# Own tiles' norms from the gmlp's row sums, and other places for scaling, weight folds and decay terms

**Trace summary.** The page is one execution under the profiler, slowest core; times in us unless marked ns, Lnnn a source line. Parts: engine busy times, 40 slices in busy tenths (PEclk is TensorE's granted clock), DMA queues, the critical chain, the costliest instruction groups (busy, mean ns, idle before and its releaser), DMA issues.

```text
span 1219.2 us, 20651 instructions; the slowest of 8 cores (1213.7 to 1219.2 us)
## 1 busy us (share of the span) xinstructions
PE 1039.6 (85%) x7640; PEld 732.6 (60%) x7640; DVE 783.9 (64%) x1031; ACT 729.5 (60%) x1050; POOL 87.8 (7%) x128
## 2 busy tenths in 40 slices
PE   3664568888878776798899999999999999999995
PEld 1221233344333332376576668888888888888884
DVE  2899888989998999967467774343433334343432
ACT  3896869988978778976477774243323333242422
POOL 1001011222121110001010000000000000000000
PEclk9887878888887877999999999999999999999998
DMA  8657859758465767879879626010101010101000
GB/s 265 176 96 157 137 93 136 106 75 145 89 98 74 124 112 122 95 126 186 159 137 224 228 93 221 16 42 29 70 2 70 2 70 1 70 2 70 1 35 35
DMA packets 19074, 121.50 MB, mean 100 GB/s; under 512 B 2336, under 2 KB 2720, under 8 KB 11680
## 3 DMA queue, kind: packets, MB, share of 16 engines
q0 software_dynamic: 10944, 65.80, 33.6%
q1 hardware_dynamic: 8032, 54.39, 13.9%
HBM read 142.99 MB, written 42.99 MB: 153 GB/s over the span
## 4 chain that ended last, share of the span: by engine, by line
PE 58%; DVE 19%; issue 10%; ACT 10%; DMA 2%; DVEq 1%; ACTq 0%; SPq 0%; POOLq 0%
PE pmem L1058 13%; PE pmem L1040 13%; PE pmem L1043 13%; ACT mem L1081 9%; PE pmem L654 8%; DVE mem L1534 6%; DVE mem L1526 5%; DVE mem L1608 4%; PE pmem L939 3%; PE pmem L918 3%; PE pmem L799 2%; DVE mem L1530 2%; ACT L1081 1%; DMA mem<-xs 1%; DMA h1d<-mem 1%
## 5 line engine op out<-in xcount | busy, mean ns | idle before, releaser
L1081 ACT ACTIVATE mem<-pmem 128x512 f32<-128x512 f32 (+5 forms) x242 | 161.9, 688 | 341.7 <-PE pmem L1043 189.6
L1081 ACT ACTIVATE mem<-mem 128x512 f32<-128x512 f32 (+8 forms) x309 | 310.2, 1046 | 58.2 <-DVE mem L1526 37.4
L1534 DVE SCALAR_TENSOR_TENSOR mem<-mem 128x512 f32<-128x512 f32 (+4 forms) x408 | 255.9, 693 | 34.3 <-ACT mem L1081 34.2
L1081 ACT ACTIVATE mem<-pmem,mem 128x256 f32<-128x256 f32 (+1 forms) x352 | 182.4, 590 | 60.2 <-DVE mem L1530 25.6
L654 PE MATMUL pmem<-mem 128*128 128x512 bf16 x640 | 178.4, 443 | 35.9 <-DVE mem L1526 35.9
L1526 DVE TENSOR_TENSOR mem<-mem,pmem 128x512 bf16<-128x512 f32 (+1 forms) x96 | 69.5, 730 | 192.0 <-ACT mem L1081 192.0
L1526 DVE TENSOR_TENSOR mem<-mem 128x1024 f32<-128x1024 f32 (+3 forms) x101 | 160.2, 1596 | 45.4 <-ACT mem L1081 41.5
L1040 PE MATMUL pmem<-mem 128*128 128x256 bf16 x1408 | 182.5, 273 | 0.0
L1043 PE MATMUL pmem<-mem 128*128 128x256 bf16 x1408 | 182.5, 273 | 0.0
L654 PEld LDWEIGHTS pmem<-mem 128*128 128x128 bf16 x640 | 70.6, 112 | 142.8 <-issue 94.5
L1058 PE MATMUL pmem<-mem 128*128 128x256 bf16 x1408 | 155.8, 273 | 0.0
(11 more groups left out here) (90 smaller groups left out, 790.5 us busy)
## 6 DMA issues: line engine op xcount, KB each, us to landing
mem<-h1d SPq DMA_DIRECT2D x14, 1024.0 KB, 7.0
mem<-xs POOLq DMA_DIRECT2D x13, 1024.0 KB, 10.9
h1d<-mem POOLq DMA_DIRECT2D x8, 1024.0 KB, 11.6
outp<-mem SPq DMA_DIRECT2D x16, 512.0 KB, 3.0
mem<-xs SPq DMA_DIRECT2D x6, 1024.0 KB, 20.4
mem<-w_uvg SPq DMA_DIRECT2D x3, 2048.0 KB, 15.3
h1d<-mem SPq DMA_DIRECT2D x6, 1024.0 KB, 6.9
mem<-wdb POOLq DMA_DIRECT2D x2, 2816.0 KB, 13.8
```

The source lines that it names most:

```text
L1081: return e.activation(out=out, in_=in_, func=func, **kw)
L1534: return e.scalar_tensor_tensor(out=out, in0=a, scalar=s, in1=b, op0=op0, op1=op1)
```

**Timings so far.**

- median of 3 executions: 1222.61 us (1222.5 to 1224.34)
- profiled execution: 1220.7 us, span 1219.2 us (cores 1213.7 to 1219.2)
- busy over the span: PE 1039.6 us (85%), DVE 783.9 (64%), ACT 729.5 (60%), POOL 87.8 (7%)
- granted clock, by core: 0.919 to 0.922
- 50 to 100 us, of 50: PE 24.78, DVE 47.35, ACT 45.57
- 300 to 350 us, of 50: PE 37.34, DVE 47.52, ACT 46.94
- 400 to 450 us, of 50: PE 37.49, DVE 47.40, ACT 37.37; granted clock 0.73
- 550 to 600 us, of 50: PE 41.73, DVE 32.56, ACT 28.23; DMA engines 0.98 busy

**Computes.**

```python
def rms_norm(x, g):
    return x * lax.rsqrt(jnp.mean(x * x, axis=-1, keepdims=True) + EPS) * g

h = rms_norm(x, n_pre_mix)                       # (2, 8192, 1024)
zu, zv, xr, gr = split(h @ w_in, 4 x 512)        # u, v: gMLP; xr, gr: recurrence
v = layer_norm(gelu(zv), ln_v_g, ln_v_b)
y_g = gelu(zu) * (tril(w_s) @ v + b_s)           # per chunk of 128 positions, 4 heads
xc = causal_dwconv(xr, conv_w, conv_b)           # width 4
r = sigmoid(xc @ w_a + b_a); i = sigmoid(xc @ w_x + b_x)
log_a = -8 * r * softplus(-lam); a = exp(log_a)
b = sqrt(-expm1(2 * log_a)) * (i * xc)
h_t = a_t * h_(t-1) + b_t                        # scan over all positions
y_r = gelu(gr) * h_t
y = concat(rms_norm(y_g), rms_norm(y_r)) @ w_out
x = x + rms_norm(y)
# then cross-attention into 256 memory tokens, then SwiGLU (2816 wide), each
# between two rms_norms and added to x
```

**Modification.**

- Own tiles (`t >= N_PRE`): the square on DVE and the eight statistics matmuls are replaced. The gMLP's per-position reciprocal norms, which are now kept for all eight pieces, are spread into a row on all partitions by four f32 matmuls with a 128x128 identity (`own_norm`); ACT then copies the row instead of taking Ln and Exp. POOL makes the identity (`cmk`) once the causal mask in that buffer has been used.
- `g_scale` stands before the second eviction in iterations before the own tiles.
- The folds of `w_u`, `w_v` and half of `w_gr` go from DVE to ACT, one or two iterations later.
- `decay_sq` and the Ln of `gain` stand before the K eviction and the second half of `conv0`, the Exp behind it.
- The last FFN tile: PE sums the second half of the squares itself, and ACT takes one Ln of a constant ahead of the last evictions.

```diff
@@ -219,7 +219,7 @@
         browL, browR = ar.at(aw_end + 10240, [512], BF16), ar.at(aw_end + 11264, [512], BF16)
         junk, cmk = ar.at(aw_end + 12288, [512], BF16), ar.at(aw_end + 13312, [128], F32)
         assert aw_end + 13824 <= TOTAL - 128
-        gs, mv, rv = gst[:, 0:4], gst[:, 4:8], gst[:, 8:10]
+        gs, mv, rv = gst[:, 32:48], gst[:, 4:8], gst[:, 8:10]
         ysum, yr2, gbn = gst[:, 12:14], gst[:, 14:16], gst[:, 16:28]
 
         def V(col):
@@ -471,7 +471,7 @@
 
             def g_rstd(j):
                 e.wait_ge(g_sl, j + 1)
-                power(gs[:, 2 * (j % 2):2 * (j % 2) + 2], gs[:, 2 * (j % 2):2 * (j % 2) + 2], g_sr)
+                power(gs[:, 2 * j:2 * j + 2], gs[:, 2 * j:2 * j + 2], g_sr)
 
             def g_vrstd(j):
                 e.wait_ge(g_bn, 4 * j + 4)
@@ -554,6 +554,12 @@
                 if t == 4:
                     e.wait_ge(k_xn, KC)
                     xg_tile(0)
+                if t == 6:
+                    e.wait_ge(c_wsf, 1)
+                    e.memset(cmk, 1.0).then_inc(c_id, 1)
+                    e.wait_ge(c_id, 2)
+                    e.affine_select(out=cmk, in_=cmk, pattern=[[-1, 128]], compare_op=ALU.is_equal, fill=0.0, base=0,
+                                    channel_multiplier=1).then_inc(c_id, 1)
                 if t == 5:
                     xg_tile(1)
                 if t == 13:
@@ -647,6 +653,17 @@
                     ins = e.matmul(halves(ps[6]), lhsT=ones1024, rhs=chunk(sq, k), start=(k == 0), stop=(k == KC - 1))
                 ins.then_inc(l_st, 1)
 
+            def own_norm(t):
+
+                c0 = 4 * (t - N_PRE)
+                e.wait_ge(g_sr, 2 * (t - N_PRE) + 2)
+                e.wait_ge(c_id, 3)
+                single(6, l_rs, t + 1)
+                for q in range(4):
+                    ins = e.matmul(ps[6][:, q * 128:(q + 1) * 128], lhsT=gs[:, c0 + q:c0 + q + 1].to_broadcast([128, 128]),
+                                   rhs=cmk, start=True, stop=True)
+                ins.then_inc(l_st, 1)
+
             def proj2(p, w_, t, h):
                 for j in range(2):
                     c = 2 * h + j
@@ -830,8 +847,10 @@
                     k_values(kv(t - 1) - 2)
                 if j1 is not None:
                     g_uv(2 * j1)
-                if t < N_PRE:
+                if t + 2 < N_PRE:
                     stat(t + 2)
+                elif t < N_PRE:
+                    own_norm(t + 2)
                 if t == 1:
                     k_stat()
                 if j1 is not None:
@@ -855,7 +874,7 @@
                 if t != N_PRE:
                     gates(t + 1, 0)
                 if N_PRE <= t < NS - 2:
-                    stat(t + 2)
+                    own_norm(t + 2)
                 if t + 1 < N_PRE:
                     project(t + 2, 0)
                 if i == 1:
@@ -952,7 +971,7 @@
             o_out(3, 1)
             m_score(0)
             m_score(1)
-            e.wait_ge(l_ln, NS)
+            e.wait_ge(l_rs, NS)
             o_out(4, 0)
             o_pstat(3)
             o_out(4, 1)
@@ -1073,7 +1092,8 @@
                 if t + 1 < NFT:
                     f_stat(fsum[0:1], f_pd, t + 1)
                 f_down(t, 1)
-            f_stat(fsum[1:3], f_yd, 2 * NFT)
+            e.wait_ge(f_yd, 2 * NFT - 1)
+            f_stat([fsum[1]] + [fsq[:, k, :] for k in range(4, KC)], f_ys, 2 * NFT)
 
 
         def act_prog(e):
@@ -1097,7 +1117,10 @@
                     e.wait_ge(l_ev, 2 * t - 2)
                     if t - 2 >= N_PRE:
                         e.wait_ge(l_gev, 2 * (t - 2 - N_PRE) + 2)
-                scale_by_exp(rs[t % 2], ps[6], l_ln, t + 1, -0.5).then_inc(l_rs, 1)
+                if t < N_PRE:
+                    scale_by_exp(rs[t % 2], ps[6], l_ln, t + 1, -0.5).then_inc(l_rs, 1)
+                else:
+                    A(rs[t % 2], ps[6], AF.Copy).then_inc(l_rs, 1)
 
             def decay(t):
                 e.wait_ge(l_th, 4 * t + 4)
@@ -1116,11 +1139,13 @@
                     e.wait_ge(o_yr, t - N_PRE)
                 A(flat(tm), flat(thr[t % 2]), AF.Square).then_inc(l_cl, 1)
 
-            def gain(t):
-                e.wait_ge(l_cl, t + 1)
-                A(flat(tm), flat(tm), AF.Ln, scale=-CL, bias=1.0).then_inc(l_m, 1)
-                e.wait_ge(l_m, 2 * t + 1)
-                A(flat(tm), flat(tm), AF.Exp, scale=0.5, bias=LNH).then_inc(l_m, 1)
+            def gain(t, parts=(0, 1)):
+                if 0 in parts:
+                    e.wait_ge(l_cl, t + 1)
+                    A(flat(tm), flat(tm), AF.Ln, scale=-CL, bias=1.0).then_inc(l_m, 1)
+                if 1 in parts:
+                    e.wait_ge(l_m, 2 * t + 1)
+                    A(flat(tm), flat(tm), AF.Exp, scale=0.5, bias=LNH).then_inc(l_m, 1)
 
             def conv0(t, h):
                 if t >= 2:
@@ -1182,10 +1207,7 @@
 
             def g_mean(j):
                 e.wait_ge(g_st, j + 1)
-                if j >= 2:
-                    e.wait_ge(g_ge, 4 * (j - 1))
-                d = gs[:, 2 * (j % 2):2 * (j % 2) + 2]
-                A(d, ps[6][:, 0:2], AF.Copy).then_inc(g_sl, 1)
+                A(gs[:, 2 * j:2 * j + 2], ps[6][:, 0:2], AF.Copy).then_inc(g_sl, 1)
 
             def g_gelu(b):
                 e.wait_ge(l_u, lpos[("UV", b, 0)] + 1)
@@ -1194,7 +1216,7 @@
                     e.wait_ge(g_ln, b - 1)
                 if b >= 4:
                     e.wait_ge(g_yb, b - 3)
-                p, r = lpair("UV", b, 0), gs[:, b % 4:b % 4 + 1]
+                p, r = lpair("UV", b, 0), gs[:, b:b + 1]
                 A(gu[(b // 2) % 2][:, 512 * (b % 2):512 * (b % 2) + 512], p[:, 0:512], AF.Gelu_apprx_tanh, scale=r).then_inc(g_ge, 1)
                 A(gv[b % 2], p[:, 512:1024], AF.Gelu_apprx_tanh, scale=r).then_inc(g_ge, 1)
 
@@ -1262,6 +1284,12 @@
                     e.wait_ge(g_yb, 16)
                 scale_by_exp(prs, ps[7][:, 0:NM], o_pl, n + 1, -0.5).then_inc(o_pr, 1)
 
+            def fold(dst, stage, ready, done, ks=range(KC)):
+
+                e.wait_ge(ready, 16)
+                for k in ks:
+                    A(dst[:, k, :], stage[:, k, :], AF.Copy, scale=vecs[:, k:k + 1]).then_inc(done, 1)
+
             def cast_x(t, q):
 
                 e.wait_ge(l_xf[2 * t + q], 16)
@@ -1280,14 +1308,22 @@
                     if 0 <= t:
                         decay(t)
                     conv0(t + 1, 0)
+                    if t == 2:
+                        fold(w_u, wus, c_wus, c_fu)
+                    if t == 4:
+                        fold(w_v, wus, c_wvs, c_fv)
+                    if t == 10:
+                        fold(w_gr, wgs, c_wgs, c_wf, range(KC // 2, KC))
+                    if j1 is not None:
+                        g_mean(j1)
+                    if 0 <= t:
+                        decay_sq(t)
+                        gain(t, (0,))
                     if kv(t - 1) is not None:
                         k_evac(kv(t - 1))
-                    if j1 is not None:
-                        g_mean(j1)
                     conv0(t + 1, 1)
                     if 0 <= t:
-                        decay_sq(t)
-                        gain(t)
+                        gain(t, (1,))
                     rstd(t + 2)
                     if t == 1:
                         k_norm()
@@ -1509,6 +1545,8 @@
                     e.wait_ge(f_po, 2 * t)
                 else:
                     e.wait_ge(a_h2, 2 * NMT)
+                if t == NFT - 1:
+                    A(small[:, 28:29], ones1[:, 0:1], AF.Ln)
                 for hf in range(2):
                     e.wait_ge(f_dn, 2 * t + hf + 1)
                     b = fpair("D", t, hf)
@@ -1537,10 +1575,10 @@
                 for c, x in enumerate(xs):
                     STT(dst[c], x, V(gcol + c), r, ALU.mult, ALU.mult).then_inc(done, 1)
 
-            def fold(dst, stage, ready, done):
+            def fold(dst, stage, ready, done, ks=range(KC)):
 
                 e.wait_ge(ready, 16)
-                for k in range(KC):
+                for k in ks:
                     TS(dst[:, k, :], stage[:, k, :], V(k), ALU.mult).then_inc(done, 1)
 
             def square(t):
@@ -1710,17 +1748,18 @@
                     if t >= 0:
                         halo(t + 1)
                     evac(t + 1, 0)
-                    square(t + 2)
+                    if t + 2 < N_PRE:
+                        square(t + 2)
                     if 0 <= t:
                         input_gate(t, 0)
                         input_gate(t, 1)
+                    if g3(t) is not None:
+                        g_scale(2 * g3(t))
+                        g_scale(2 * g3(t) + 1)
                     evac(t + 1, 1)
                     if j2 is not None:
                         g_moments(2 * j2)
                         g_moments(2 * j2 + 1)
-                    if g3(t) is not None:
-                        g_scale(2 * g3(t))
-                        g_scale(2 * g3(t) + 1)
                     taps(t + 1, 0)
```

(17 more changed lines are left out.)

**Outcome.** Run time went down by 1.8%.

The changed kernel took 1201.82 us (median) against 1223.47 us, a ratio of 0.982 with a 95% interval of 0.9806 to 0.9834. Both medians include one slow execution of four, which the ratio leaves out; without it the kernel before has the 1222.61 us given above. Measured again on another chip it was 1202.92 against 1222.62 us, 0.9837 (0.9814 to 0.9861). Each carries an uncertainty of 3 to 4 us, and would be 2 us larger against the first ratio.

The account below looks back on a forecast made before the run. VectorE was taken to set the pace in the first 500 us, with ScalarE almost as full. Gains of 7 + 4 + 7 + 2.5 = 20.5 us, nearly all on the path, gave 1202 us, range 1189 to 1213.

Parts of the forecast that it names:

- folds and the first two squares off VectorE: First 500 us: twenty folds moved to ScalarE and two squares removed from VectorE; only 7 us counted as gained.
- scaling and decay terms at other places: Tiles before the end: reordered operations fill ScalarE's wait for evictions and VectorE's for the projection; 4 us together.
- norms in the own tiles: Own tiles: statistics matmuls no longer hold up TensorE's order; about 13 us leave its chain, 7 us counted.
- last tile's sum and table load: Kernel's end: 1.89 us reduction and 1.28 us table load leave the chain; about 2.5 us gained.
- Scaling: Gmlp tiles: scaling fills VectorE's wait for the projection, 20.6 us in 12 tiles; 4 us together with the decay terms.
- Decay terms: Decay square and its Ln before the second conv half fill ScalarE's eviction wait; 4 us together with the scaling.
- First two squares: Own tiles: of four squares of 2.28 us leaving VectorE, the first two counted with the folds, 7 us together.
- a loss to DMA near 550 us: Around 550 us, where DMA engines are 98% busy, transfers may take back a few us of the gain.
- The rival, ScalarE as the limit: ScalarE, busy 46.9 of 50 us at 300 to 350 us, becomes the limit: about 1228 us; slower given 0.05.
- One reading: First 500 us: VectorE sets the pace, busy 44 to 48 of every 50 us from 50 to 350 us.

**Why the prediction was right in its time and wrong in its parts.**

1202 us was forecast and 1201.82 us measured. Four terms made up the forecast's sum of 20.5 us. The first three were measured by putting that part of the change back alone and taking the difference of the ratios to the kernel before. The runs give 20.0 us, but put together differently. (An iteration here is the time from one tile's scans on VectorE to the next tile's; iterations 12 and 13 are the first own tiles.)

| term | forecast | measured, how |
|---|---|---|
| folds and the first two squares off VectorE | 7 | 2.2, folds put back; the two squares about 0.3, held in the norms' 5.9 |
| scaling and decay terms at other places | 4 | 9.2, both put back |
| norms in the own tiles | 7 | 5.9, norms put back |
| last tile's sum and table load | 2.5 | 2.7, from the two traces |

**The main cause of the gain is the place of the gmlp's scaling, closely followed by the own tiles' norms.** With scaling and decay terms both at their old places the kernel took 1209.25 us, with the decay terms alone at theirs 1202.92 us; by their ratios to the kernel before on the same chips (0.9912 and 0.9843) the scaling's place is 8.4 us. With the norms taken from squares and statistics matmuls again it took 1206.57 us, 5.9 us more by the ratios. Each figure is uncertain by 3 to 4 us, and VectorE's iterations add up to about 7 us for the scaling and 6.5 for the norms. So that these two are the largest parts is likely, and their order is not certain; the folds' 2.2 us and the decay terms' 0.7 us can't be told from nothing by time alone.

**Scaling: mechanism right, size wrong.** The forecast said that the two scaling operations fill VectorE's wait for the projection, but it counted 4 us for them and the decay terms together. In iteration 10, with the scaling behind the eviction, VectorE waited 3.77 us for the projection; with it ahead, 1.68 us. From 60 to 500 us its waits for the projection fell by 6.1 to 8.1 us on the three cores looked at (on core 4 from 23.9 to 17.8). The step that failed was to read the wait from the old trace, where it was only 0.88 us on that core: the change takes a 2.28 us square out of that very gap in iterations 10 and 11, so without the scaling there it grows to the 3.77 us. The scaling gives 2.1 us in iteration 10, 1.1 in 11, 1.2 in 12, 2.2 in 5 to 9 and about 0.4 in the rest. Of the 2.1 us, 1.3 are the scaling's own time; 0.8 are the projection's sixteen matmuls, which took 5.79 us at a granted clock of 0.62 and 5.02 at 0.71. In iteration 12 the scaling has its old place in both kernels; what gives 1.2 us there are shorter waits for the projection (1.6 against 3.1 us in all on core 4), whose cause stays open.

**Decay terms: a gain on most cores, and none on the slowest.** At their old places a core with the same wait for its input tile took 2.3 us more (1191.2 against 1188.9), most of it in iteration 4 (+1.9), but the slowest core's profiled span was 1201.1 us either way. Over all cores and the executions behind the ratios the mean span was 1197.0 us with them back and 1193.9 without: 3.1 us on the mean core. But the forecast had them fill ScalarE's wait for VectorE's evictions, and that wait changes little: from 60 to 500 us it is 19.1 us with the decay terms at their old places and 19.3 with the new ones on core 4, 25.9 and 25.0 on core 1, 29.8 and 26.8 on core 5, where the input tile comes late. So that step is not borne out, and what gains the 1.9 us in iteration 4, where a weight fold also stands on ScalarE, stays open.

**First two squares: counted as gained, worth almost nothing.** With four unused squares put back on VectorE, iterations 10 and 11 grew by 0.3 us and 0, since it waited for TensorE there instead; iterations 12 and 13 grew by 2.1 and 1.3. All four, 9.1 us of work, cost 3.2 us.

**Folds: near the forecast on the fastest core, half lost on the slowest.** Back on VectorE they cost the fastest core 5.3 us and the slowest 2.6, as means over the executions and set against the kernel before on the same chips. (The profiled spans alone, 1188.2 to 1194.3 and 1201.1 to 1201.3 us, are of two chips.) The forecast looked for a loss to DMA near 550 us. It came near 126 us: VectorE waits up to 11.4 us for an input tile, on other cores in other executions, and on none with the folds back. The later fold of `w_u` puts the next weight load (107.4 us) beside that tile's (107.1 us). The Trainium skill ("DMA: Bandwidth & Descriptors", "Issuing engines are not separate DMA queues") says that transfers of different issuing engines interleave on the same 16 DMA engines, which fits; and with the folds back the load was issued over 7 us ahead of the tile on every core. But folding `w_u` one iteration earlier, with the load issued 5.9 us ahead, left one core waiting 9.5 us, so what slows the tile stays open.

**Norms: nearly right in size, and half on another path.** The forecast put all 7 us on TensorE's chain. That chain lost the statistics matmuls (3.57 us) and their wait for the square (4.82 us) in iteration 12, and the gates behind them started 4.1 us earlier, as they then waited 2.00 us for ScalarE after 2.07 us of new norm matmuls. But four unused squares on VectorE, with the new norms kept, lengthen iteration 12 by the same 2.1 us as the old norms do: the square stood right ahead of the scans, and TensorE's earlier gates gave nothing there. In iteration 13 the gates waited 6.71 us for ScalarE; there the old norms cost 3.7 us and the unused square 1.3, so TensorE's order has its share. In all about 3.2 us of the 5.9 are VectorE's squares, which the forecast had put at nothing for these two tiles, and 2.7 TensorE's order.

**The end: right.** The forecast took the reduction and the table load off the last chain. From the last square to the end of the span, 14.1 us became 11.4; no run has this part put back alone.

**The rival, ScalarE as the limit, did not come true.** It was busy 8.6 us more in all, and its waits for VectorE's evictions fell from 34.2 to 23.4 us. The 1228 us given for it had no sum behind it.

**One reading was wrong.** VectorE was said to be busy 44 to 48 of every 50 us from 50 to 350 us. In the kernel before it is 42.5 from 100 to 150 and 39.5 from 150 to 200 us, so there it is not its work alone that sets the pace.

That the sum came out within half a microsecond is partly chance: the folds and squares were sized 4.5 us too high, and the orders 5.2 us too low.

**What to carry to other kernels.**

When an operation is taken away from between two dependent steps, ask what then fills the gap: here the 2.28 us square left a wait for the projection, and it was moving other ready work into it that paid. Size a reordering on the schedule as it will be after the other edits, not on the old trace. On several cores, look at the fastest and the slowest core apart: the folds' move gave 5.3 us on the fastest and 2.6 on the slowest, which is the one that is timed, and the decay terms' new place gave 3.1 us on the mean core and nothing on the slowest.

**What the runs showed of the hardware.**

- Four f32 matmuls of 128 columns took 2.07 us (shown as eight records), 0.52 us each, against 3.57 / 8 = 0.45 us for a bf16 matmul of 512 columns in the same stage, both at a granted clock of 0.50. In iteration 10, at 1.00, the four took 1.05 us, 0.26 each, against 3.62 / 16 = 0.23. The Trainium skill ("FP8 and Floating Point Precision", "TensorE Precision Notes") says that true FP32 takes four passes through the array; four passes of 128 columns are 512, and the trace agrees to within a sixth.
- One input tile, issued between 104.7 and 107.5 us on the eight cores, made VectorE wait nothing on one core and 11.4 us on another in the same execution.
- The fold took 0.41 to 0.48 us on VectorE and about 0.64 us on ScalarE (12.5 us / 20 = 0.63).
